# Roots on ScalarE, inverses eliminated in portions, and three loads per chunk in the gated DeltaNet part of a hybrid decoder step

### What is the reference?

```python
def _l2norm(x):
    return x * lax.rsqrt(jnp.sum(x * x, -1, keepdims=True) + L2_EPS)
...
    decay = jnp.exp(jnp.where(causal, g[..., :, None] - g[..., None, :], -jnp.inf))
    kb = k * beta[..., None]
    m = jnp.where(strict, jnp.einsum('bnhid,bnhjd->bnhij', kb, k) * decay, 0.0)
    rhs = jnp.concatenate([v * beta[..., None], kb * jnp.exp(g)[..., None]], axis=-1)
    sol = lax.linalg.triangular_solve(m + jnp.eye(chunk, dtype=m.dtype), rhs,
                                      left_side=True, lower=True, unit_diagonal=True)
...
    def step(s, xs):
        u_c, w_c, qk_c, qd_c, kd_c, gl_c = xs
        v_new = u_c - jnp.einsum('bhck,bhkv->bhcv', w_c, s)
        o = jnp.einsum('bhck,bhkv->bhcv', qd_c, s) + jnp.einsum('bhij,bhjv->bhiv', qk_c, v_new)
        s = s * jnp.exp(gl_c)[..., None, None] + jnp.einsum('bhck,bhcv->bhkv', kd_c, v_new)
        return s, o
```

### Which lines change?

1. GpSimd's three `pow` operations go. ScalarE takes square roots (`roots`, after it has evacuated the first attention q job), VectorE takes reciprocals and makes the scales (`sums_out`), with the split of pair 0 between the two halves of that work.
2. VectorE's elimination, two halves before, is cut in six portions, with the VectorE parts of the samples' recurrence between them. The 16 by 16 inverse of chunk 0 moves from VectorE to the end of GpSimd's program. VectorE's evacuation of the tails waits for the stores of the large inverses alone.
3. A is stored as it is read: 4 + 2 + 1 stores per head in place of one, and rows of 32 or 64 numbers in place of 128. A chunk's inverses and its block M lie together in `mats`. The delta net loads `d_ld`, `d_dense` and `d_C`, three transfers per chunk in place of nine. `d_dense` is packed, and GpSimd writes it into `d_UTM` with a mask (`spread`, 128x768), in place of scaling the keys (128x512).
4. The keys are no longer scaled; the product K S is, per token, when VectorE makes rhs (four scalar_tensor_tensor of 128x128 in place of two tensor_tensor of 128x256). `d_ld` has 6 buffers in place of 3. The loads for prompt attention are issued at chunk 6 in place of ahead of chunk 3.

```diff
-        self.g_rows, self.key_rows = scratch("g_rows", (NT * GH, P)), scratch("key_rows", (NT * GH, P))
-
-        self.a_rows = scratch("a_rows", (GH, NT, P, P))
-
-        self.inverses = scratch("inverses", (NT, P, 2, GH, BLK))
+        self.g_rows = scratch("g_rows", (NT * GH, P))
+
+        self.mats = scratch("mats", (NT, P, 3, GH, BLK))
+
+        self.corners = scratch("corners", (NT, P // 2, GH, P // 2))
...
             def store_A(h):
                 sp.wait_ge(A_scaled, START + h + 1)
-                sp.dma_start(p.a_rows[h].rearrange("t i j -> i t j"), E[h % 2][:, :, :]).then_inc(A_stored[h % 2], 16)
+                A, done = E[h % 2], A_stored[h % 2]
+                for b in range(BLOCKS):
+                    at = slice(BLK * b, BLK * b + BLK)
+                    sp.dma_start(p.blocks[h, b].rearrange("t i j -> i t j"), A[at, :, at]).then_inc(done, 16)
+                for r in (slice(0, P // 2), slice(P // 2, P)):
+                    sp.dma_start(p.mats[:, r, 2, h, :].rearrange("t i j -> i t j"), A[r, :, r.start:r.start + BLK]).then_inc(done, 16)
+                sp.dma_start(p.corners[:, :, h, :].rearrange("t i j -> i t j"), A[P // 2:P, :, 0:P // 2]).then_inc(done, 16)
...
             def load_blocks(h):
                 for b in range(BLOCKS):
-                    at = slice(BLK * b, BLK * b + BLK)
-                    sp.dma_start(Ab[place(h, b), h % 2, :, :], p.a_rows[h, 1:NT, at, at]).then_inc(blocks_loaded, 16)
-
-            def store_inverses(part, flat_tile, tile0):
+                    sp.dma_start(Ab[place(h, b), h % 2, :, :], p.blocks[h, b, 1:NT]).then_inc(blocks_loaded, 16)
...
+            def store_inverses(part, flat_tile):
                 for hh in range(2):
                     for b in range(BLOCKS):
-                        to = p.inverses[1:NT, BLK * b:BLK * b + BLK, part, 2 * hh:2 * hh + 2, :]
+                        to = p.mats[1:NT, BLK * b:BLK * b + BLK, part, 2 * hh:2 * hh + 2, :]
                         of = flat_tile[place(2 * hh, b), 0:2 * BLK * BLK].rearrange("p (i n) -> p i n", i=BLK)
                         sp.dma_start(to.rearrange("t i h j -> t i (h j)"), of).then_inc(inverses_stored, 16)
-                to = p.inverses[0, M0:P, part, :, BLK - N_META:BLK]
...
-                    sp.wait_ge(A_stored[1], START + 32)
+                    sp.wait_ge(A_stored[1], START + 2 * A_PARTS)
                     load_blocks(GH - 1)
-                    sp.dma_start(first[0][:, :, :], p.a_rows[:, 0, M0:P, M0:P]).then_inc(first_loaded, 16)
+                    sp.dma_start(first[0][:, :, :], p.blocks[:, BLOCKS - 1, 0, BLK - N_META:, BLK - N_META:]).then_inc(first_loaded, 16)
+            sp.wait_ge(U_turned, START + 1)
+            store_inverses(0, T_flat)
+            store_inverses(1, U_flat)
+            store_pair(PAIRS - 2)
             sp.wait_ge(eyes_stored, START + 16 * BLOCKS)
-            sp.wait_ge(U_turned, START + 1)
             sp.wait_ge(U0_turned, START + 1)
-            store_inverses(0, T_flat, first[1])
-            store_inverses(1, U_flat, first[0])
-            store_pair(PAIRS - 2)
+            for part in range(2):
+                to = p.mats[0, M0:P, part, :, BLK - N_META:BLK]
+                sp.dma_start(to.rearrange("i h j -> h i j"), first[1 - part][:, :, :]).then_inc(first_stored, 16)
...
-            sp.wait_ge(inverses_stored, START + 16 * 2 * (2 * BLOCKS + 1))
+            sp.wait_ge(inverses_stored, START + 16 * 4 * BLOCKS)
+            sp.wait_ge(first_stored, START + 32)
...
-            def turn_key_scale():
-                pe.wait_ge(key_scaled, START + 1)
-                pe.transpose(KEY_ROWS, flat(key[:, :, :]), p.ident).then_inc(key_turned, 1)
-
...
+            def roots():
+
+                act.wait_ge(q_raised, START + 1)
+                act.wait_ge(smp_raised, START + 2)
+                act.wait_ge(raised, START + GH)
+                act.activation(p.rq[:, :, :], p.rq[:, :, :], ACT.Sqrt).then_inc(q_rooted, 1)
+                act.activation(sq_s[:, :, :], sq_s[:, :, :], ACT.Sqrt).then_inc(smp_rooted, 1)
+                act.activation(norm2[:, :, :], norm2[:, :, :], ACT.Sqrt).then_inc(lengths, 1)
+
...
                 evacuate(n + 1)
+                if i == 0:
+                    roots()
                 follow(n)
...
                 flat, n = sq_s[:, :, :].rearrange("p a n -> p (a n)"), GH * NS
                 dve.tensor_scalar(flat[:, 0:n], SMP_SUMS[:, 0:n], float(DK), DK * L2_EPS, ALU.mult, ALU.add).then_inc(smp_raised, 1)
                 dve.tensor_scalar(flat[:, n:], SMP_SUMS[:, n:], L2_EPS, None, ALU.add).then_inc(smp_raised, 1)
+
+            def sums_out():
                 dve.wait_ge(smp_rooted, START + 1)
+                dve.reciprocal(sq_s[:, :, :], sq_s[:, :, :]).then_inc(inverse_lengths, 1)
+                dve.wait_ge(q_rooted, START + 1)
+                dve.reciprocal(p.rq[:, :, :], p.rq[:, :, :])
+                dve.wait_ge(lengths, START + 1)
+                dve.reciprocal(norm2[:, :, :], norm2[:, :, :]).then_inc(inverse_lengths, 1)
+                dve.wait_ge(decays_made, START + 1)
+                dve.scalar_tensor_tensor(out=p.key[:, :, :], in0=p.key[:, :, :], scalar=-1.0, in1=rate[:, :, :], op0=ALU.mult, op1=ALU.mult)
+                dve.wait_ge(inverse_lengths, START + 1)
                 dve.tensor_tensor(ld[:, 0:2 * GH, :], ld[:, 0:2 * GH, :], sq_s[:, :, :], ALU.mult).then_inc(smp_scaled, 1)
+                dve.wait_ge(inverse_lengths, START + 2)
+                dve.tensor_tensor(p.v_scale[:, :, :], norm2[:, :, :], p.beta[:, :, :], ALU.mult)
 
...
             decayed_keys(GH - 1)
+            sums_raised()
+            split_pair(0)
             sums_out()
-            split_pair(0)
             keys(0)
             recurrence_first()
             begin_inverses()
-            eliminate(range(BLK // 2))
+            eliminate(range(0, 5))
+            recurrence_second()
+            eliminate(range(5, 12))
+            recurrence_third()
+            eliminate(range(12, 18))
             split_pair(1)
             keys(1)
-            recurrence_rest()
-            eliminate(range(BLK // 2, BLK - 1))
+            recurrence_fourth()
+            eliminate(range(18, 24))
+            recurrence_fifth()
+            eliminate(range(24, BLK - 1))
             turn_inverses()
-            first_inverse()
             split_pair(2)
             keys(2)
-            dve.wait_ge(inverses_stored, START + 16 * 2 * (2 * BLOCKS + 1))
+            recurrence_last()
+            dve.wait_ge(inverses_stored, START + 16 * 4 * BLOCKS)
...
-            def roots():
-                minus_half = p.con[:, C_MH:C_MH + 1]
-                rq = p.rq[:, :, :].rearrange("p o h -> p (o h)")
-                pool.wait_ge(q_raised, START + 1)
-                pool.tensor_tensor(rq, rq, minus_half.broadcast_to([P, OWN_TILES * GH]), ALU.pow).then_inc(q_rooted, 1)
-                flat = sq_s[:, :, :].rearrange("p a n -> p (a n)")
-                pool.wait_ge(smp_raised, START + 2)
-                pool.tensor_tensor(flat, flat, minus_half.broadcast_to([P, 2 * GH * NS]), ALU.pow).then_inc(smp_rooted, 1)
 
...
-            def key_scales():
-                minus_half = p.con[:, C_MH:C_MH + 1].unsqueeze(1).broadcast_to([P, NT, GH])
-                pool.wait_ge(decays_made, START + 1)
-                pool.tensor_tensor(key[:, :, :], key[:, :, :], rate[:, :, :], ALU.mult).then_inc(key_scaled, 1)
-                pool.tensor_tensor(norm2[:, :, :], norm2[:, :, :], minus_half, ALU.pow).then_inc(lengths, 1)
-                pool.wait_ge(lengths, START + 1)
-                pool.tensor_tensor(p.v_scale[:, :, :], norm2[:, :, :], p.beta[:, :, :], ALU.mult).then_inc(lengths, 1)
+            def first_inverse():
+                A0, T0 = first
+                n = N_META
+                pool.wait_ge(first_loaded, START + 16)
...
+                for j in range(n - 1):
+                    shape = [GH, n - 1 - j, j + 1]
+                    term = term0[:, 0:shape[1] * shape[2]].rearrange("p (i j) -> p i j", i=shape[1])
+                    pool.wait_ge(reduced0, START + j + 1)
+                    pool.tensor_tensor(term, A0[:, j + 1:, j].unsqueeze(2).broadcast_to(shape),
+                                      T0[:, j, 0:j + 1].unsqueeze(1).broadcast_to(shape), ALU.mult).then_inc(outer0, 1)
+                    rows = T0[:, j + 1:, 0:j + 1]
+                    pool.wait_ge(outer0, START + j + 1)
+                    pool.tensor_tensor(rows, rows, term, ALU.subtract).then_inc(reduced0, 1)
+                pool.wait_ge(reduced0, START + n)
+                pool.tensor_copy(A0[:, :, :], T0[:, :, :].rearrange("p j i -> p i j")).then_inc(U0_turned, 1)
 
...
-                if n == at["sq", 0] + 1:
-                    roots()
-                    key_scales()
-            pool.wait_ge(lengths, START + 2)
-
-            pool.wait_ge(q_rooted, START + 1)
+
...
+            first_inverse()
...
```

(121 more changed lines are left out.)

61 lines of the change are left out of this document (33 added, 28 removed).

### What did one profiled run look like?

The page is one execution under the profiler, slowest core; times in us unless marked ns, Lnnn a source line. Parts: engine busy times, 40 slices in busy tenths (PEclk is TensorE's granted clock), DMA queues, the critical chain, the costliest instruction groups (busy, mean ns, idle before and its releaser), DMA issues. The chain is left out here.

```text
span 1007.7 us, 15025 instructions; the slowest of 8 cores (971.8 to 1007.7 us)
## 1 busy us (share of the span) xinstructions
PE 818.6 (81%) x5764; PEld 527.8 (52%) x5764; DVE 525.7 (52%) x938; ACT 349.8 (35%) x726; POOL 339.1 (34%) x275
## 2 busy tenths in 40 slices
PE   2899995999999999929969262567888869997996
PEld 1687882455555545604535131456777725665443
DVE  5756650557878667121652931123444457993344
ACT  4443533362524225202313000123333266882320
POOL 1235341144253334581202000124322144772711
PEclk9999997999999888757987665567999968998899
DMA  6452312244444422314120065953455044644700
GB/s 197 133 199 96 136 64 59 50 83 131 104 137 105 136 66 90 73 48 123 43 74 21 3 147 120 159 129 89 118 121 121 8 106 135 147 119 120 215 25 22
DMA packets 118557, 102.53 MB, mean 102 GB/s; under 512 B 50993, under 2 KB 100393, under 8 KB 117462
## 3 DMA queue, kind: packets, MB, share of 16 engines
q1 hardware_dynamic: 115926, 93.18, 34.5%
q0 software_dynamic: 2560, 8.39, 3.0%
HBM read 73.88 MB, written 27.67 MB: 101 GB/s over the span
## 5 line engine op out<-in xcount | busy, mean ns | idle before, releaser
L904 PE MATMUL ps<-hT_hi,c_w_hi 128*128 128x512 f16 (+1 forms) x480 | 176.6, 376 | 31.5 <-POOL c_w_lo L1403 19.4
L904 PE MATMUL ps<-hT_lo,c_w_hi 128*128 128x512 f16 (+1 forms) x480 | 176.3, 375 | 0.0
L904 PE MATMUL ps<-hT_hi,c_w_lo 128*128 128x512 f16 (+1 forms) x480 | 175.5, 374 | 0.0
L1403 POOL TENSOR_TENSOR c_w_lo<-w_raw,c_w_hi 128x1024 f16<-128x1024 f32 x23 | 63.3, 2756 | 168.0 <-ACT w_raw L997 168.0
L904 PEld LDWEIGHTS ps<-hT_hi,c_w_hi 128*128 128x128 f16 x480 | 50.1, 104 | 82.5 <-issue 25.5
L491 PE MATMUL ps<-wt_hi,hT_hi 128*128 128x264 f16 (+2 forms) x296 | 85.1, 288 | 8.7 <-DVE wt_lo L421 3.3
L491 PE MATMUL ps<-wt_hi,hT_lo 128*128 128x264 f16 (+2 forms) x296 | 85.1, 288 | 0.0
L491 PE MATMUL ps<-wt_lo,hT_hi 128*128 128x264 f16 (+2 forms) x296 | 85.0, 287 | 0.0
L904 PEld LDWEIGHTS ps<-hT_hi,c_w_lo 128*128 128x128 f16 x480 | 50.1, 104 | 53.3 <-issue 27.3
L904 PEld LDWEIGHTS ps<-hT_lo,c_w_hi 128*128 128x128 f16 x480 | 49.9, 104 | 49.9 <-issue 24.5
L542 ACT ACTIVATE h<-ps,lnT 128x128 f32<-128x128 f32 x136 | 49.5, 473 | 48.1 <-PE ps L484 48.1
(11 more groups left out here) (410 smaller groups left out, 1757.4 us busy)
## 6 DMA issues: line engine op xcount, KB each, us to landing
w_raw<-w_blocks SPq DMA_DIRECT2D x24, 512.0 KB, 5.2
xin<-x SPq DMA_DIRECT2D x17, 512.0 KB, 4.2
d_ld<-chan SPq DMA_DIRECT2D x17, 512.0 KB, 4.5
v_rows<-vb SPq DMA_DIRECT2D x17, 256.0 KB, 2.2
chan<-c_y_v SPq DMA_DIRECT2D x4, 1088.0 KB, 4.4
chan<-c_y_k SPq DMA_DIRECT2D x4, 1088.0 KB
d_scale<-key_rows SPq DMA_DIRECT2D x17, 256.0 KB, 5.3
k_split<-c_y_k SPq DMA_DIRECT2D x4, 1032.0 KB, 4.6
```

Source lines behind the costliest of these rows:

```text
L904: m = pe.matmul(ps[:, ci if full else OWN_BANK, 0:width], pairs[n % 3][a][:, c, :], src[b][:, c, c0:c0 + width], start=(c == 0 and k == 0) ...
L1403: pool.tensor_tensor(pairs[n % 3][1][:, :, :], raw[n % 2][:, :, :], pairs[n % 3][0][:, :, :], ALU.subtract).then_inc(w_low, 1)
```

### How fast was the old version?

| | |
|---|---|
| median of 3 runs | 1005.37 us (993.73 to 1007.76) |
| profiled execution, its own time | 1009.59 us |
| span of the slowest core (core 1) | 1007.7 us (cores 971.8 to 1007.7) |
| mean granted TensorE clock, core 1 | 0.866 (cores 0.866 to 0.911) |
| busy | TensorE 818.6 us (81%), VectorE 525.7 (52%), ScalarE 349.8 (35%), GpSimd 339.1 (34%) |
| GpSimd, `pow` on 128x64 (L1412), at 423.82 us | 10.53 us |
| GpSimd, low part of a weight block (L1403), two at 446.18 us | 4.20 us |
| ScalarE, loading a table of functions | 1.28 us each |
| VectorE, inverse of chunk 0 (L1270 to L1284) | 569.67 to 577.3 us |
| VectorE, four scalar_tensor_tensor of 128x128 from PSUM (L1362) | 1.12 us |
| VectorE, rhs of the delta net (L1745), two tensor_tensor of 128x256, in one step | 0.80 us |
| sync queue, store of the A tiles of head 3 (L743), issued | 448.69 us |
| sync queue, first loads that wait for that store (L748) | 455.99 us |
| TensorE busy in 40 slices of 25.2 us, tenths | 2899995999999999929969262567888869997996 |

### Did it help?

Faster: a run takes 7.1% less time than it did.

The changed kernel takes 932.02 us (median of 4 runs, 929.3 to 949.43) against 1006.57 us of the kernel before (median of 4, 993.73 to 1016.92): ratio 0.929, 95% interval 0.917 to 0.941. In some executions of any kernel here some cores of one die (0 to 3 or 4 to 7) run at a lower granted clock and finish later; a ratio with an interval leaves such executions out, so it is not quite the quotient of the medians. The profiled execution took 933.25 us, its slowest core 931.4 us.

The account below looks back on a forecast made before the run. It took TensorE to carry the channel projections, with idle gaps, and transfers to bound the delta net's beginning. Sum: 16 + 20 + 4 + 26 - 5 - 6 + 2 = 57, so about 947 us; predicted 945 us, range 920 to 972.

Parts of the forecast that it names:

- its last line: Whole kernel: predicted 945 us, range 920 to 972, after a sum giving about 947; faster by over 2% at 0.91.
- The roots: Channel projections: ScalarE's square roots replace GpSimd's powers, TensorE's idle 19.4 us becomes about 3 us, 16 us gained.
- VectorE's elimination in portions: Channel projections: the tails' 21.1 us wait for a copy behind the elimination and chunk 0's inverse goes, 20 us gained.
- The evacuation of the tails: End of the channel projections: VectorE no longer waits 14.4 us for the last inverse store, some 4 us gained.
- The new wait behind the small stores: TensorE waits anew: A in 128-byte pieces delays the last head's blocks, samples' second step follows the first portion; 6 us lost.
- The case feared most: Slower side: each of four stores of A takes about 27 us, not 7, putting 80 us on TensorE's path; about 1029 us.
- The delta net: Start of the delta net: fewer packets bring the first update about 20 us forward and remove most of 7.6; 26 gained.
- The second part: Delta net's first four update intervals: most of the 7.6 us above the later cadence goes, within the 26 us gained.
- The longer rhs: Delta net steps: rhs operations take 1.12 against 0.80 us, lengthening a step by about 0.3 us; 5 us lost over 17 chunks.

### Why was the prediction right in the total and wrong in one stage?

The prediction was 945 us (920 to 972) and the time 932 us. It expected 36 us from the channel projections and 21 us from the delta net. Measured, in medians over the cores, the delta net starts 63.3 us sooner and is 4.5 us shorter. So the total came out near the forecast because two errors of opposite sign partly cancel, 27 us too little in the first stage and 16 us too much in the second; that is luck and not a good sum. The 57 us of the sum off 1005.4 give 948 us, not the 947 it wrote, and its last line goes 3 us lower without a reason.

**The main cause** of the 7.1% is that TensorE no longer stands still in the channel projections. With the roots alone put back on GpSimd the ratio to the kernel before, run beside it, was 0.956 in place of 0.929, and the delta net began 20.5 us later. With VectorE's order alone put back the ratio was 0.967, and the delta net began 33.5 us later. With both put back it was 0.990, so a gain of 1% was left.

**The roots: right, a little small.** The prediction took 16 us, from a wait of 19.4 us less 3 us for ScalarE's roots. The wait went: three square roots behind a table load, 1.28 us and 0.21 to 0.24 us each, fitted in before the weight copies, and TensorE then waited 2.3 us for ScalarE at another place, behind a second table load. Put back, the gap was 22.4 us on core 0, and the delta net began 20.5 us later.

**VectorE's elimination in portions: right in kind, too small.** The prediction took 20 us, from TensorE's wait of some 21 us at the tails for a copy that stood behind the elimination. With VectorE's old order put back, two waits came back on core 3, 23.5 us at the tails and 6.3 us in the samples' recurrence, which the prediction did not count, and the delta net began 33.5 us later. The other 3.7 us are not told apart; the first products behind the long wait ran at the lower clock (0.63 us in place of 0.38).

**The evacuation of the tails: right, a little small, and mostly not by the portions.** The prediction took 4 us, since VectorE no longer waits 14.4 us there for the last store of the inverses. TensorE's wait that hung on it was 6.6 us on core 3 and went. It stayed away with VectorE's old order put back, where VectorE waited 6.6 us, and with the roots put back as well, where it waited 5.4 us. What is left then is the new layout with its order of stores, the large inverses ahead of chunk 0's, and with that the delta net begins 8.7 us sooner than before. That this order is the cause is argued and not shown: no run takes it back alone.

**The new wait behind the small stores: wrong.** The prediction took 6 us for A stored in pieces. From the first store of the last head to the first load that waits for all of them there were 9.2 us (421.20 to 430.38), against 7.3 us before (448.69 to 455.99), and TensorE has no wait for VectorE above 1.2 us between there and the delta net on core 3. The Trainium skill, page "DMA: Bandwidth & Descriptors", section "Why small descriptors are slow (HBM only)", states a fixed overhead for every packet, which weighs more on a small one. No run here shows that apart: of the 9.2 us, 4.6 went by until the last of the seven stores was issued, and that one landed 4.6 us later. The case feared most, stores of 27 us in place of 7 that put 80 us on TensorE's path, is far from that, and no run shows a store of 27 us.

**The delta net: this step failed.** The prediction took 26 us for its fewer transfers: 20 for an earlier first update of the state and most of 7.6 that the first four intervals between updates took above their later cadence. The first update did come 23.7 us earlier (26.1 us after the stage's start in place of 49.8), with three loads where nine stood; with the roots and VectorE's order both put back it still came 24.7 us after the start. The second part did not come: the first four intervals took 43.0 us in place of 40.0, as the fourth rose from 8.7 to 12.7 us. In it TensorE waited 3.8 us on core 3 for the keys of chunk 7, which stand in the queue behind the moved loads of prompt attention; that these loads are the cause is read from the queue's order, and no run puts them back. The longer rhs was sized well as to its own length, a step of 8.69 in place of 8.36 us. What was missed is what that does to TensorE. Its single wait in a step went from 1.40 to 1.73 us, and then the granted clock no longer stayed at 1.00 but fell to the lower of its two levels (1.2 in place of 2.4 GHz) in some steps, which then took 3.1 us more in a pair of two. From the first to the last update the stage took 158.3 us in place of 139.5, so 18.8 us were given back, against the 5 us that the prediction took for the longer rhs. In the kernel before, with this form of rhs and nothing else changed, the same stretch took 152.1 us and the whole kernel 1.3% longer (ratio 1.013): 5.3 us of the 12.6 are its length, and 7.3 are left for the clock. In the changed kernel, eight useless transposes in that wait brought the clock to 1.00 and every ordinary step to 8.69 us late in the stage on all cores. The last twelve intervals between updates then took 103.3 to 103.4 us on every core, in place of 114.3 us and, in a second profile, 110.6 us (medians); 103.5 is what the 99.5 us of before and twelve times 0.33 us make. So the loss of clock, 7 to 11 us of the 18.8, is shown from both sides. The Trainium skill, page "TensorE: Matmul & The Clock Gate", section "What's actually happening", says that the clock gate sets the clock by how busy TensorE has been recently. The trace agrees: with the transposes, TensorE was busy for 1.04 us more in a step and the clock was 1.00 on all eight cores from 640 to 690 us.

What stays open: whether the moved loads of prompt attention make the fourth interval longer, and what of the last 1% belongs to the earlier start, to the fewer loads and to the new place of the key scale. Nor is it shown why the clock stays up on some cores of the changed kernel and falls on others, at the same wait of 1.73 us.

### What carries over to other kernels?

Find TensorE's longest single waits first, and ask what stands ahead of the awaited instruction in the other engine's program: here two waits of some 20 us came from other work placed in front of one short operation. Where TensorE is close to busy but waits once in every step, price a longer operation on the chain twice, by its own length and by what the longer wait does to the granted clock; a step that is only 4% longer lost 9% in this stage in the kernel before. The check is cheap: fill the wait with products that nothing reads, and see whether the stage gets shorter. Cut the stage where its limit changes when you do so: here the last twelve steps, which no load holds up, told the clock apart to 0.1 us.

### What did the runs show of the hardware?

- A GpSimd power of 128x68 took 11.22 us and of 128x64 10.53 us; ScalarE's square root of 128x68 took 0.24 us and VectorE's reciprocal 0.52 us, with 1.28 us for a table load.
- Four scalar_tensor_tensor of 128x128 from PSUM took 1.12 us, two tensor_tensor of 128x256 0.80 us.
- A wait of TensorE of 1.40 us in a step of 8.36 us left the granted clock at 1.00 on six of eight cores (700 to 720 us); 1.73 us in 8.69 us did not, with stretches of 0.77 to 0.90; 0.85 us left after 1.04 us of idle transposes, and it was 1.00 again on all eight.
- GpSimd's masked spread of 128x768 took 1.48 us, its scaling of the keys of 128x512 1.27 us.
